# A two-layer hybrid decoder step: adaLN matmuls placed in pieces, sample-state buffers in the y tile

## What was changed

The adaLN matmul is cut into pieces: four are issued at the start (shift and scale of layer 0's mixer), two before the sample stage, six before the LayerNorm that follows block 0's mixer, twelve (layer 1) after block 0's FFN. The bias is written into mod beforehand, and each piece adds to it. The three buffers Sst become eight, which lie in the part of y that belongs to prompt block 3; vtoks and vmask move from F_all to the part of block 2, in four tiles each. The sample stage takes PSUM banks 0 to 2, and what follows it until the next block's projections takes banks 3 to 7. In the recurrence the odd chunks get a scratch set of their own (H_all grows from 17 to 23 tiles).

```diff
-    H_all = sb("H_all", [128, 17, 512], BF16)
+    H_all = sb("H_all", [128, 23, 512], BF16)
...
-    Sst = [sb(f"Sst{i}", [128, 4, 128]) for i in range(3)]
...
+        elif bs == "sample":
+            i = (0, 1, 2)[st.setdefault("sm_", 0) % 3]
+            st["sm_"] += 1
+        elif bs == "main5":
+            i = (3, 4, 5, 6, 7)[st.setdefault("m5", 0) % 5]
+            st["m5"] += 1
...
-    def mod_layer(l):
+    for l_ in range(2):
+        for kind_ in range(6):
+            cp("dve", mod[:, l_, kind_, :, :], adab[:, l_, kind_ * 8:(kind_ + 1) * 8].unsqueeze(2).broadcast_to([128, 8, 1 + NS]),
+               (("F", 8),), tuple(("mod", l_, kind_, ec) for ec in range(8)))
+
+    def mod_piece(l, pc):
+        tag0 = P.tag
         P.tag = "mod"
         awl = ada_w[l].rearrange("(k p) n -> p k n", p=128)
-        for pc in range(12):
-            t, wk = wload([(lambda t: wv(t, KC, 512), awl[:, :, pc * 512:(pc + 1) * 512])])
-            wvv = wv(t, KC, 512)
-            kind = pc // 2
-            pt, pk = bank()
-            for e4 in range(4):
-                for k in range(KC):
-                    mm(pt[:, e4 * 17:(e4 + 1) * 17], wvv[:, k, e4 * 128:(e4 + 1) * 128], csil[:, k, :],
-                       wk + (("csil",),), (pk,), start=(k == 0), stop=(k == KC - 1))
-            for e4 in range(4):
-                ec = (pc % 2) * 4 + e4
-                if kind in (1, 4):
-                    tsc("dve", mod[:, l, kind, ec, :], pt[:, e4 * 17:(e4 + 1) * 17], 1.0 / ALPHA, adab[:, l, kind * 8 + ec:kind * 8 + ec + 1],
-                        ALU.mult, ALU.add, (pk, ("F", 8)), (("mod", l, kind, ec),))
-                else:
-                    tsc("dve", mod[:, l, kind, ec, :], pt[:, e4 * 17:(e4 + 1) * 17], adab[:, l, kind * 8 + ec:kind * 8 + ec + 1], None,
-                        ALU.add, ALU.bypass, (pk, ("F", 8)), (("mod", l, kind, ec),))
-
-    mod_layer(0)
-    mod_layer(1)
+        t, wk = wload([(lambda t: wv(t, KC, 512), awl[:, :, pc * 512:(pc + 1) * 512])])
+        wvv = wv(t, KC, 512)
+        kind = pc // 2
+        bs_ = st.get("bankset")
+        st["bankset"] = "all"
+        pt, pk = bank()
+        st["bankset"] = bs_
+        for e4 in range(4):
+            for k in range(KC):
+                mm(pt[:, e4 * 17:(e4 + 1) * 17], wvv[:, k, e4 * 128:(e4 + 1) * 128], csil[:, k, :],
+                   wk + (("csil",),), (pk,), start=(k == 0), stop=(k == KC - 1))
+        s_ = (1.0 / ALPHA) if kind in (1, 4) else 1.0
+        for e4 in range(4):
+            ec = (pc % 2) * 4 + e4
+            stt(mod[:, l, kind, ec, :], pt[:, e4 * 17:(e4 + 1) * 17], s_, mod[:, l, kind, ec, :], ALU.mult, ALU.add,
+                (pk, ("mod", l, kind, ec)), (("mod", l, kind, ec),))
+        P.tag = tag0
+
+    mod_queue = [(0, pc) for pc in range(4, 12)] + [(1, pc) for pc in range(12)]
+    for pc in range(4):
+        mod_piece(0, pc)
+
+    def mod_emit(n):
+        for _ in range(n):
+            if mod_queue:
+                mod_piece(*mod_queue.pop(0))
...
         if blk == 0:
+            mod_emit(2)
             P.tag = "sample_gdn"
+            st["bankset"] = "sample"
             sample_gdn()
+            st["bankset"] = "main5"
...
+        if blk == 0:
+            mod_emit(6)
         layer_norm(0, 0, blk)
...
-        hb = 0
+        hb = 0 if s == 0 else 17
...
+        NSL = 8
+        Sst = [_T(y[:, i, 3 * TB:4 * TB].rearrange("p (a b) -> p a b", a=4)) for i in range(NSL)]
+        sstk = lambda sl: ("y", sl, 3)
...
+        vt_t = [_T(y[0:NS, i, 2 * TB:3 * TB].rearrange("p (a b) -> p a b", a=4)) for i in range(4)]
+        vm_t = [_T(y[0:NS, 4 + i, 2 * TB:3 * TB].rearrange("p (a b) -> p a b", a=4)) for i in range(4)]
+        vtk = lambda i: ("y", i, 2)
+        vmk = lambda i: ("y", 4 + i, 2)
...
-            cp("act", vtoks[:, q4 * 4:(q4 + 1) * 4, :].rearrange("p a b -> p (a b)"), pv[0:NS, :], (pvk,), KF03 + K_sconv)
+            cp("act", vt_t[q4][:].rearrange("p a b -> p (a b)"), pv[0:NS, :], (pvk,), (vtk(q4),))
         for b in range(NS):
-            tsc("dve", vmask[:].rearrange("p a b -> p (a b)"), vtoks[:].rearrange("p a b -> p (a b)"), cst[0:NS, C_ID + b:C_ID + b + 1], None,
-                ALU.mult, ALU.bypass, KF03 + (KCST,), KF47)
+            for q4_ in range(4):
+                tsc("dve", vm_t[q4_][:].rearrange("p a b -> p (a b)"), vt_t[q4_][:].rearrange("p a b -> p (a b)"), cst[0:NS, C_ID + b:C_ID + b + 1], None,
+                    ALU.mult, ALU.bypass, (vtk(q4_), KCST), (vmk(q4_),))
             for q4 in range(4):
-                sl = it % 3
+                sl = it % NSL
                 it += 1
-                dma("sp", Sst[sl][:], S_in[b, q4 * 4:(q4 + 1) * 4].rearrange("h k v -> k h v"), f"sin{sl}", (), (("Sst", sl),))
+                dma("sp", Sst[sl][:], S_in[b, q4 * 4:(q4 + 1) * 4].rearrange("h k v -> k h v"), f"sin{sl}", (), (sstk(sl),))
                 pu_t, pu_k = bank()
                 for hh in range(4):
                     h = q4 * 4 + hh
-                    mm(pu_t[:, hsl_(hh)], ktoks[:, h // 2, :], vmask[:, h, :], K_ktoks + KF47, (pu_k,))
+                    mm(pu_t[:, hsl_(hh)], ktoks[:, h // 2, :], vm_t[q4][:, hh, :], K_ktoks + (vmk(q4),), (pu_k,))
                 for hh in range(4):
                     h = q4 * 4 + hh
                     stt(Sst[sl][:, hh, :], Sst[sl][:, hh, :], sm[:, 1, b * NH + h:b * NH + h + 1], pu_t[:, hsl_(hh)], ALU.mult, ALU.add,
-                        (("Sst", sl), ("u", 1), pu_k), (("Sst", sl),))
-                dma("sp", sS_o[b, q4 * 4:(q4 + 1) * 4].rearrange("h k v -> k h v"), Sst[sl][:], f"sout{sl}", (("Sst", sl),), ())
+                        (sstk(sl), ("u", 1), pu_k), (sstk(sl),))
+                dma("sp", sS_o[b, q4 * 4:(q4 + 1) * 4].rearrange("h k v -> k h v"), Sst[sl][:], f"sout{sl}", (sstk(sl),), ())
...
         ffn(0, [blk, "s"] if blk == 2 else [blk])
+        if blk == 0:
+            mod_emit(12)
```

More of the change, by code:

```diff
@@ L156, in _list_schedule @@
         self.sim_end = max(free.values())
+        self.fin = fin
         return order
@@ L329, in build_program @@
     Fw = [_T(F_all[:, i, :]) for i in range(9)]
-    Hs = [_T(H_all[:, i, :]) for i in range(17)]
+    Hs = [_T(H_all[:, i, :]) for i in range(23)]
     pre = Fw[4]
@@ L374, in _next_bank @@
     def _next_bank():
-        if st.get("bankset") == "proj":
+        bs = st.get("bankset")
+        if bs == "proj":
             i = BANKS_PJ[st.setdefault("pj", 0) % len(BANKS_PJ)]
             st["pj"] += 1
+        elif bs == "sample":
[4 more added lines that the diff above has]
+            st["m5"] += 1
         else:
@@ L1100, in sample_gdn @@
             for q4 in range(4):
-                sl = it % 3
+                sl = it % NSL
                 it += 1
-                dma("sp", Sst[sl][:], S_in[b, q4 * 4:(q4 + 1) * 4].rearrange("h k v -> k h v"), f"sin{sl}", (), (("Sst", sl),))
+                dma("sp", Sst[sl][:], S_in[b, q4 * 4:(q4 + 1) * 4].rearrange("h k v -> k h v"), f"sin{sl}", (), (sstk(sl),))
                 for hh in range(4):
                     h = q4 * 4 + hh
-                    mm(pS_t[:, (b * NH + h) * 2:(b * NH + h) * 2 + 2], Sst[sl][:, hh, :], kqs[:, b, h, :], (("Sst", sl),) + K_kqs, (pS_k,))
+                    mm(pS_t[:, (b * NH + h) * 2:(b * NH + h) * 2 + 2], Sst[sl][:, hh, :], kqs[:, b, h, :], (sstk(sl),) + K_kqs, (pS_k,))
         pS4 = pS_t[:].rearrange("p (b h t) -> p b h t", b=NS, h=NH)
```

## The program it belongs to

```python
def run_group(x, c, ...):
    mod = jnp.einsum('bd,lde->lbe', jax.nn.silu(c), ada_w) + ada_b[:, None, :]
    y = x
    for i in range(DEPTH):                                   # DEPTH = 2
        sh_m, sc_m, ga_m, sh_f, sc_f, ga_f = jnp.split(mod[i][:, None, :], 6, axis=-1)
        u = y * (1 + sc_m) + sh_m
        if i % N_MIXERS == 0:
            h, S, cv = gdn_mixer(u, ...)                     # gated DeltaNet, chunked
        else:
            h, pb = pool_mixer(u, ...)                       # causal multi-scale means
        y = layer_norm(DN_ALPHA * y + ga_m * h, ln_g[i, 0], ln_b[i, 0])
        u = y * (1 + sc_f) + sh_f
        y = layer_norm(DN_ALPHA * y + ga_f * swiglu(u, ffn_w_up[i], ffn_w_down[i]), ...)
# one token with state S (what the sample group does):
#   v_new = beta * (v - a * S^T k);  o = (a * S^T + ...) q;  S = a * S + k v_new^T
```

## Baseline

| what | value |
|---|---|
| time, median of 2 runs | 4366.79 us (4327.06 to 4406.52) |
| the profiled execution: its own time | 4336.09 us |
| its span on the slowest core | 4334.5 us (cores: 4256.2 to 4334.5) |
| PE busy | 3040.9 us, 70% |
| DVE busy | 1964.1 us, 45% |
| ACT busy | 1618.8 us, 37% |
| POOL busy | 937.2 us, 22% |
| chain that ended last | PE 45%, DMA 20%, ACT 12%, issue 11%, DVE 9% |
| ws<-ada_w loads | 24 of 1024 KB, issued from 1.6 to 186.2 us |

### Its profile

How to read it: one execution, slowest core, us unless ns; L and a number is a source line. 1 busy time by engine, 2 the same in 40 slices (tenths; PEclk the granted TensorE clock), 3 DMA queues, 4 the chain that set the end, 5 groups by cost and what they waited for, 6 DMA issues and landing times.

```text
span 4334.5 us, 60844 instructions; the slowest of 8 cores (4256.2 to 4334.5 us)
## 1 busy us (share of the span) xinstructions
PE 3040.9 (70%) x18874; PEld 1804.2 (42%) x18874; DVE 1964.1 (45%) x4163; ACT 1618.8 (37%) x3077; POOL 937.2 (22%) x1506
## 2 busy tenths in 40 slices
PE   0277777856867777886777886777677576867676
PEld 0245456854335455333454543444443232333232
DVE  1157663243137766316766523666751423242322
ACT  0056662001236665305665332565641312222221
POOL 1233431000023333112433300333311011010100
PEclk9978876557888877887887798777889798988888
DMA  9922214456652112572221265222127374556566
GB/s 146 145 30 30 30 28 104 132 154 148 97 74 30 25 26 45 89 105 40 30 30 30 50 92 78 30 30 30 30 40 106 50 110 71 88 83 93 74 93 136
DMA packets 373883, 309.25 MB, mean 71 GB/s; under 512 B 13344, under 2 KB 367904, under 8 KB 372512
## 3 DMA queue, kind: packets, MB, share of 16 engines
q0 software_dynamic: 259024, 232.87, 37.1%
q1 hardware_dynamic: 114544, 72.49, 5.9%
HBM read 511.45 MB, written 28.16 MB: 124 GB/s over the span
## 4 chain that ended last, share of the span: by engine, by line
PE 45%; DMA 20%; ACT 12%; issue 11%; DVE 9%; POOL 1%; DVEq 0%; ACTq 0%; SPq 0%; POOLq 0%
PE ps L425 44%; DMA ws<-w_up 7%; DMA ws<-w_down 4%; DMA ws<-ada_w 4%; ACT F_all L400 3%; ACT H_all L417 3%; DVE F_all L405 2%; ACT L400 2%; DMA Sst<-S_in 2%; DMA sS<-Sst 1%; DVE F_all L412 1%; ACT y L400 1%; DVE H_all L420 1%; DVE H_all L412 1%; DMA ws<-w_out 1%
## 5 line engine op out<-in xcount | busy, mean ns | idle before, releaser
L425 PE MATMUL ps<-uf,ws 128*128 128x512 bf16 x2816 | 708.7, 414 | 203.1 <-DMA ws<-w_up 143.6
L425 PE MATMUL ps<-H_all 128*128 128x128 bf16 x5120 | 530.9, 259 | 211.0 <-ACT H_all L417 131.8
L425 PEld LDWEIGHTS ps<-H_all 128*128 128x128 bf16 x5120 | 418.6, 117 | 347.8 <-issue 330.3
L425 PE MATMUL ps<-u,ws 128*128 128x512 bf16 x1600 | 444.8, 416 | 159.2 <-DVE u L405 85.7
L425 PEld LDWEIGHTS ps<-uf,ws 128*128 128x128 bf16 x2816 | 289.6, 104 | 596.4 <-issue 340.8
L425 PE MATMUL ps<-big,ws 128*128 128x512 bf16 x1920 | 457.7, 392 | 48.9 <-DMA ws<-w_down 40.8
L417 ACT ACTIVATE H_all<-ps 128x512 bf16<-128x512 f32 (+1 forms) x514 | 305.8, 595 | 314.3 <-PE ps L425 274.8
L405 DVE TENSOR_TENSOR big<-F_all,ps 128x512 bf16<-128x512 f32 x176 | 109.6, 682 | 658.5 <-PE ps L425 654.2
L400 ACT ACTIVATE H_all<-y 128x512 bf16<-128x512 f32 x128 | 77.0, 625 | 843.0 <-DVE y L412 553.4
L400 ACT ACTIVATE F_all<-ps 128x512 f32<-128x512 f32 (+1 forms) x288 | 136.6, 532 | 629.4 <-PE ps L425 617.3
L405 DVE TENSOR_TENSOR H_all<-H_all,ps 128x512 bf16<-128x512 bf16 x384 | 261.7, 681 | 156.4 <-PE ps L425 155.0
(11 more groups left out here) (168 smaller groups left out, 4331.7 us busy)
## 6 DMA issues: line engine op xcount, KB each, us to landing
ws<-w_up POOLq DMA_DIRECT2D x80, 1024.0 KB, 9.5
ws<-w_in POOLq DMA_DIRECT2D x32, 1024.0 KB, 8.4
Sst<-S_in SPq DMA_DIRECT2D x128, 256.0 KB, 3.2
ws<-w_down POOLq DMA_DIRECT2D x32, 1024.0 KB, 9.9
ws<-ada_w POOLq DMA_DIRECT2D x24, 1024.0 KB, 11.6
ws<-w_in POOLq DMA_DIRECT2D x32, 512.0 KB, 7.7
ws<-w_out POOLq DMA_DIRECT2D x16, 1024.0 KB, 9.1
sS<-Sst SPq DMA_DIRECT2D x64, 256.0 KB, 3.4
```

Of the source, the lines that this page charges most:

```text
L425: P.add("pe", lambda e: e.matmul(out, lhsT, rhs, start=start, stop=stop), r, w, cost=c)
```

## Expected

The prediction took queued weight loads to bound the start and three state buffers the second pass. From about 4335 us, -132 + 18 + 70 - 63 - 10 - 25 = -142 gave 4195 us, range 4110 to 4285.

## On the chip

The kernel now needs 3.8% less time.

The changed kernel takes 4177.5 us (median of 11 runs, 4150.91 to 4312.78) against 4333.09 us (10 runs, 4309.33 to 4406.52) in the same comparison. The ratio is 0.9621, with a 95% interval of 0.9586 to 0.9655: 3.8% faster, 164 us of 4333.

What follows compares the result with a forecast made beforehand.

Steps and rivals of the forecast that it cites:

- The front: Kernel start: with four adaLN pieces left instead of 24, they end near 65 us instead of about 197, minus 132 us.
- The twelve layer-1 pieces: After block 0's FFN, ahead of block 1's projections: 85 us of loading, 15 of it hidden, plus 70 us.
- The six ahead of the LayerNorm: Ahead of block 0's LayerNorm: six adaLN pieces cost 43 us of loading, 25 of it hidden, plus 18 us.
- The second pass: Sample stage's second pass, 228 us: eight state buffers leave PE and DMA as limits, near 165 us, minus 63 us.
- LayerNorm and FFN under the tail: After the sample stage: vtoks and vmask leave F_all, so LayerNorm and FFN start under its tail, minus 10 us.
- The recurrence: A second scratch set lets a chunk begin before its predecessor's levels end: an eighth of 211.0 us waited, minus 25 us.
- The other side: Whole kernel: no moved load hides (128 us), second pass gains only 20, recurrence loses 60; about 4370 us, no change.

## Afterwards

### Why the prediction was right, and where its terms were not

The prediction was 4195 us (4110 to 4285), -142 us; measured were 4177.5 us and -164 us. Direction, size and range held, the terms less so. By the traces the front and the twelve pieces came as forecast; from the first state store to block 0's last w_down load 55 us were forecast (+18 - 63 - 10) and 42 measured, and elsewhere 25 were forecast and 57 measured. That a term too large and one too small made up for each other is luck.

**The main cause.** The kernel waits less in three places, worked out from the traces: the front is 135 us shorter, of which the twelve layer-1 pieces give 71 us back later, net -64; and from the first state store to the end of block 0's FFN the kernel is 42 us shorter (393.4 to 351.6, to the FFN's last w_down load) although eight adaLN pieces are now loaded before that FFN. The rest, -54 us, lies ahead of the first state store (-15) and between the first projections of block 1 and of block 3 (-39); of the latter, 17 are also there in the trace of the kernel with the moves alone. By parts that were run: the moves alone bring 32 us (ratio 0.9925, give or take 15 us); with three state buffers in place of eight the changed kernel loses 54 us (0.9746 against 0.9621, give or take 23); with one scratch set for the recurrence it loses 37 us (0.9707, give or take 22). These overlap and need not sum to 164, but most of the gain is in buffers and scratch, not in the moves that head the change. The largest part by these runs, though the intervals overlap, is the state buffers: with eight, the update waits 14.0 us for the state instead of 75.4. What it brings that vtoks and vmask left F_all, and that vmask is now four tiles, no run shows by itself.

**The front (forecast -132, measured -135).** Right. The time of a piece was read from matmul counts per 50 us, 7.1 us each, and four pieces behind the other start-up loads end near 54 to 65 us.

**The twelve layer-1 pieces (forecast +70, measured +70.7).** Right: 85 us of loading, about 15 hidden. They stand in the ring of two weight buffers ahead of block 1's w_in, and PE works 23 of 82 us there.

**The six ahead of the LayerNorm (forecast +18).** This is the step that failed. These are the rest of layer 0's pieces, and I counted what their loads cost where they stand; that was already 35 us with the moves alone. I did not count what they displace. With all 24 pieces in front, block 0's FFN runs under the second pass and the stretch from the first state store to block 1 takes 331 us; with layer 0's twelve in front and layer 1's twelve behind the FFN it takes 395 us; in the changed kernel 455 us. Moving layer 0's eight pieces out of the front won 53 us there and lost 60 here, and the kernel with them in front is not told apart in time (0.9680, 0.9616 to 0.9744). What they do is hold the ring of weight buffers: in the changed kernel both buffers keep adaLN pieces from 783 to 880 us, since PE comes to their matmuls only at the end of the pass, and for 99 us no weight is loaded, w_up among them.

**The second pass (forecast -63, measured -34).** The wait was read rightly: three buffers, each loaded, updated and stored in turn, made the update wait 75.4 us for S_in, and with eight that is 14.0 us. The new limit was named wrongly. I put it at 165 us by PE and DMA; it came to 190. With the PSUM banks no longer divided, the pass had eight banks instead of three, no weight loads and only a third of w_out's matmuls beside it, and took 127 us at a DMA share of 0.88: 97 us less than in the kernel before, which has eight banks too and three buffers. How much of the 63 us between 127 and 190 goes to the banks and how much to the work beside the pass was not separated. Nor was its length what set the end: that kernel was not measurably faster (0.9671, 0.9602 to 0.9740), since w_out and the adaLN pieces then ran behind the pass instead of beside it. The Trainium skill, "DMA: Bandwidth & Descriptors", section "Issuing engines are not separate DMA queues", says that transfers started by different engines run on the same 16 DMA engines and interleave. The traces agree: with eight buffers a state store landed in 3.6 to 4.6 us (median, by core) where no weight load ran beside the pass, in 3.7 to 4.9 in the changed kernel, and in 6.1 to 7.0 where all of block 0's w_up loads ran beside it.

**LayerNorm and FFN under the tail (forecast -10).** Too small as a mechanism and hidden by the six pieces. With vtoks and vmask out of F_all, block 0's LayerNorm and FFN could start under the pass. Freed F_all, divided banks and eight buffers together took the stretch up to block 1 from 426 to 331 us with the adaLN pieces out of the way, 95 us, where I had 73 for pass and tail; with the moved pieces in it, from 516 (moves alone) to 455 us, 61 us. So two parts of the change work against each other. None of the three was tried alone with the pieces in front.

**The recurrence (forecast -25).** The size was right: with one scratch set PE idles 29 us more in the recurrence of blocks 0 to 2, and by the ratio the kernel takes 37 us more. The row it was derived from was not: the wait of the matmuls from H_all went from 211.0 to 224.3 us over the change. Which engine a group waits for changes with the order; idle time of PE by stretch is the measure.

**Not forecast.** From block 2's first w_out load to block 3's first w_in load the kernel is 15 us shorter (301.0 to 285.5) with PE as idle as before (55.8 and 54.0 us) and busy for 14 us less (246.4 to 232.3). In part that is clock: it is 0.90 in the mean instead of 0.88, and 40 us of PE's busy time instead of 55 fall where 0.50 was granted. In part it is order: 1688 matmuls lie in the stretch instead of 1721, and the other 33 run outside it. What set either was not settled.

**The other side.** The strongest case against, about 4370 us, wanted nothing of the moved loads to hide and the reordered recurrence to lose 60 us. The moved loads came near it (in the stretch before the FFN they cost more than they saved), but the recurrence gained.

### What to carry to other kernels

Work moved out of a prologue is worth the prologue's time minus what it displaces at its new place, and in a ring of buffers that is everything behind it: look not only at the wait that the new load makes but at which later stage could have run under an earlier one and now can't. A stage that gets shorter alone (190 to 127 us here) can bring nothing when the work that ran beside it merely runs later; compare from the first event of the stage to the first event after everything that may overlap it. And when several parts are put in together, take out one at a time: here one part's best effect, the FFN under the state traffic, was switched off by another.

### What the runs showed of the hardware

- The sample stage's first pass keeps PE busy for 109.86 of 112 us with fp32 matmuls of two columns, and the granted clock is 0.50 (1.2 GHz) throughout, in both kernels. The Trainium skill, "TensorE: Matmul & The Clock Gate", section "Part 1: The HAM clock gate (the "warmup" mystery)", lets the clock rise after a sustained busy stretch; by the profile's busy time the trace does not agree here. In the second pass the clock changed between 0.50 and 1.00, and was at 1.00 in stretches where w_out's or LayerNorm's matmuls ran beside the fp32 ones: 0.64 in the mean over the changed kernel's 192 us, with 128 matmuls of w_out, against 0.52 over the 127 us of the kernel with undivided banks, with 42 of them. The pass's fp32 matmuls took 369 ns in the mean in the first and 420 in the second.
- The state's 256 KB transfers, load and store together, reached 244 GB/s on one core at a DMA share of 0.88 with eight buffers and eight banks; with three buffers, eight banks too, the kernel before stayed at 152 GB/s and 0.60.
- An adaLN piece (1 MB in bf16) took about 7 us when loads stood back to back at the start of the kernel before (7.1 by the matmul counts, 6.7 by the twenty issues from 58.1 to 186.2 us), and 7.0 us behind block 0's FFN in the changed one (twelve issued from 1053.3 to 1130.6 us), though a single load took some 11 us to land in both. The DMA share was 0.99 and 1.10 there, which speaks for the DMA engines as what sets the pace; a third weight buffer was not tried.
